# Two loads of 4 KB rows or one load of 8 KB rows for each half of four experts' weights

## The chip, the cores and the metric

The kernel runs on one core of a Trainium2 chip. The metric is the time on the device in microseconds (us), the median of several runs. The profile comes from one further execution, taken by the hardware profiler.

## The reference, cut to what matters

The program is a network block with RWKV-7 and mLSTM mixing, then a mixture of experts, and then a second block (gated linear attention, windowed attention, two MLPs). The change lies in the mixture of experts. A router gives each of 256 tokens one of four groups of experts and, in it, two of eight experts. All weights are float32.

```python
def per_sequence(args):                              # xs: 256 tokens x 1024; cw: weight of each expert
    xs, cw = args
    hg = jnp.einsum('sd,edf->sef', xs, w_gate)       # w_gate, w_up: 32 experts x 1024 x 256
    hu = jnp.einsum('sd,edf->sef', xs, w_up)
    act = jax.nn.silu(hg) * hu * cw[..., None]
    return jnp.einsum('sef,efd->sd', act, w_down)    # w_down: 32 experts x 256 x 1024
```

## The kernel before, in words

The kernel doesn't compute every expert for every token. It gathers up to 32 tokens for each expert, and works on four experts (a quad) at a time: the 128 columns or rows of TensorE are four blocks of 32. The list `ITEMS` has twelve items in a fixed order: eight of kind "main", the eight quads, and four of kind "over", which take what didn't fit into an expert's 32 places. "main" items are 0, 1, 2, 4, 6, 8, 9 and 11, "over" items 3, 5, 7 and 10. In the text, g, u and d with the number of an item mean its gate, up and down weights, so u9 is the up half of item 9.

A half (gate or up) of a quad is 4 MB: 32 KB in each of 128 partitions, 8 KB for each expert. In HBM these 8 KB (8 rows of 256 numbers) lie in a row. Halves take turns in three homes, `HOME_OF[n] = n % 3`: two in `ring` (called `gu_w`), the third in `arena` as four areas `third_gu`. Down weights (4 MB for a quad) have a home in `arena`, except for items 5 and 11, which use a home of the halves.

**Who loads.** SyncE (SP) issues the loads of the main items in the order of the list `LOADS`, "g1 u1 g2 d1 u2 d2 g4 u4 d4 g6 u6 d6 g8 u8 g9 d8 u9 d9 g11 u11 d11". Item 0 is loaded earlier. Before a half it waits until TensorE has finished the half that was in this home (`half_freed`, semaphore `t_gu`); before a down load, until the item before is done with the down home (`t_dn`). All these loads go through one queue, q1, in which the 16 DMA engines find them one behind the other. Behind them on SP's list are the weights of the second block (L881).

**Indirect loads.** GpSimd (POOL) issues the loads of the over items: for each of the three parts (gate, up, down) four indirect loads, one for each place in the quad, in which each of 128 partitions picks a row of 8 KB by an index (`over_half_in` L732, `over_down_in` L744). An index beyond the table moves nothing. These go through another queue, q0, and they are issued whether or not an expert is overfull.

**Who waits.** TensorE runs, for an item i, `gate_up(i, 0)`, `gate_up(i, 1)`, `scatter(i - 1)`, `turn(i)`, `down(i)`, with the gathering of the next tokens at some of them; before or after an over item the halves of item i + 1 are put around `down(i)`. `gate_up` multiplies in 8 steps k of 128 rows, four matmuls of 32 columns a step (L2930), `down` (L2957) in two steps f. Before the change each half of a main item came as two loads, r = 0 with the rows of k = 0 to 3, and r = 1 with those of k = 4 to 7, with a semaphore each, and TensorE waited for them at k = 0 and k = 4. For an over item it waits for all four indirect loads of the half at k = 0, and `down` waits for all four of its part.

Of the kernel before, what the change touches and what calls it, by code (L numbers as in the profile page):

```python
# [20 lines left out]
P = 128  # L21
D = 1024
# [12 lines left out]
SLOT = 2048  # L35
# [3 lines left out]
QE = 4  # L39
# [9 lines left out]
HOME_OF = [n % HOMES for n in range(2 * NI)]  # L49
# [9 lines left out]
FILLS = {n: sum(1 for m in range(n) if HOME_OF[m] == HOME_OF[n] and ITEMS[m // 2][0] == "main") for n in range(2 * NI)}  # L59
# [111 lines left out]
def program(nc, A, out):  # L171
    ctx = ExitStack()
    with ctx:
# [3 lines left out]
        def sem(name):  # L177
            return ctx.enter_context(nc.semaphore(name))
# [23 lines left out]
        def area(kb, words):  # L202
            return arena[:, int(kb * KB):int(kb * KB) + words]
# [66 lines left out]
        t = {s: sem("t_" + s) for s in "n w m r i o q e bn bg bs bo l0 pn pp l1".split()}  # L270
# [65 lines left out]
        third_gu = (0, 8, 40, 16)  # L336
        gu_w = ring[:, :, :].rearrange("p (c e) n -> p c e n", c=2)
# [68 lines left out]

        moe_in = ring_in[0:6]
        over_in = [sem(f"over_in{i}") for i in range(3)]
        third_in = [sem(f"third_in{i}") for i in range(2)]
        ada2_in = [sem(f"ada2_in{i}") for i in range(2)]  # L410
        rt_in, par2_in, bias_out, bias_in, nrm_in, pool_in = (
            sem(n) for n in ("rt_in", "par2_in", "bias_out", "bias_in", "nrm_in", "pool_in"))
# [299 lines left out]
        def main_half_in(sp, i, half, blocks=range(QE)):  # L712
            q, n = ITEMS[i][1], 2 * i + half
            s_ = HOME_OF[n]
            if n >= HOMES:
                half_freed(sp, n)
            w = A[("moe_w_gate", "moe_w_up")[half]][0][QE * q:QE * q + QE].rearrange("e (p r t) n -> p e r (t n)", p=P, r=2)
            for r in range(2):
                if s_ < 2:
                    sp.dma_start(gu_w[:, s_, :, D * r:D * r + D], w[:, :, r, :]).then_inc(moe_in[2 * s_ + r], 16)  # L720
                else:
                    for b in blocks:
                        sp.dma_start(area(third_gu[b] + 4 * r, D), w[:, b, r, :]).then_inc(third_in[r], 16)

        def over_half_in(pool, i, half):
            o, n = ITEMS[i][1], 2 * i + half
# [18 lines left out]
                                        in_offset=bass.IndirectOffsetOnAxis(ap=pick_i[:, QE * o + b:QE * o + b + 1], axis=0),  # L745
                                        bounds_check=NE * P - 1, oob_is_err=False).then_inc(over_in[2], 16)

        def half_landed(pe, i, half, r):
            kind, o = ITEMS[i]
            n = 2 * i + half  # L750
            if kind == "over":
                pe.wait_ge(over_in[half], 16 * QE * (o + 1))
            elif HOME_OF[n] < 2:
                c = 2 * HOME_OF[n] + r
                pe.wait_ge(moe_in[c], len(range(c, len(stream), RING)) * 16 + 16 * (FILLS[n] + 1))
            else:
                pe.wait_ge(third_in[r], 16 * QE * (FILLS[n] + 1))

        def down_landed(pe, i, f):
            kind, n = ITEMS[i]  # L760
# [1753 lines left out]
        def _(pe):  # L2514
# [29 lines left out]
            c = Counter(pe, t["w"])  # L2544
# [53 lines left out]
            for h in range(4):  # L2598
                ins = nc.tensor.matmul(ps[:, 2 + h // 2, (h % 2) * 256:(h % 2) * 256 + 256], sel4[:, h, :], mrow[0:4, 5, :],
                                       start=True, stop=True)  # L2600
# [13 lines left out]
            for tt in range(TT):  # L2614
                for h in range(4):
                    parts = [(0, 0)] if tt == 0 else [(0, 128), (1, 256)]
                    for i, (s_, o) in enumerate(parts):
                        nc.tensor.matmul(ps[:, tt, P * h:P * h + P], mz[:, h, o:o + P], vm[:, s_, P * h:P * h + P],
                                         start=i == 0, stop=i == len(parts) - 1)
                    for i, (s_, o) in enumerate(parts):  # L2620
                        ins = nc.tensor.matmul(ps[:, 2, 4 * tt + h:4 * tt + h + 1], mz[:, h, o:o + P], ones[:, 0:1],
                                               start=i == 0, stop=i == len(parts) - 1)
# [34 lines left out]
            c = Counter(pe, t["r"])  # L2657
# [6 lines left out]
            for i in range(4):  # L2664
                for j in range(2):
                    o, rows = (i % 2) * 256, slice(64 * j, 64 * j + 64)
                    ins = nc.tensor.matmul(ps[:, 2 * j + i // 2, o:o + 256], wup[rows, j, P * i:P * i + P], u[rows, 12, :],
                                           start=True, stop=True)
# [3 lines left out]
            for i in range(4):  # L2672
                ins = nc.tensor.matmul(ps[:, 6 + i // 2, (i % 2) * 256:(i % 2) * 256 + 256], headblk[:, :], sq[:, i, :],
                                       start=True, stop=True)
# [42 lines left out]
            c = Counter(pe, t["i"])  # L2717
# [79 lines left out]
            for ch in range(NC):  # L2797
                r0, tt = CH * (ch % 2), ch // 2
                rows, toks = slice(r0, r0 + CH), slice(CH * ch, CH * ch + CH)
                if ch:  # L2800
                    pe.wait_ge(v["s"], 5 * ch)
                    for i in range(4):
                        ins = nc.tensor.matmul(ps[rows, 0, P * i:P * i + P], ar[:, i, 0, toks], state[:, ch, i, :],
                                               start=True, stop=True)
# [8 lines left out]
                if ch < NC - 1:  # L2813
                    pe.wait_ge(a["s"], ch + 1)
                    for i in range(4):
# [3 lines left out]
                                               start=False, stop=True)  # L2819
# [6 lines left out]
            c = Counter(pe, t["o"])  # L2826
# [36 lines left out]
            c = Counter(pe, t["e"])  # L2863
# [50 lines left out]
            def gate_up(i, half):  # L2914
                if i == 0:
                    pe.wait_ge(a_gv, 5)
                elif i == 1:
                    pe.wait_ge(v_fin, 1 + FIN[2, 0])
                elif half == 0:
                    pe.wait_ge(v_turn, 3 * i - 3)  # L2920
                home = HOME_OF[2 * i + half]
                for k in range(KT):
                    if k % 4 == 0:
                        half_landed(pe, i, half, k // 4)
                        pe.wait_ge(a_hg, 2 * (i // 2) + k // 4 + 1)
                        pe.wait_ge(v_hg, 2 * (i // 2) + k // 4 + 1)
                    for j in range(QE):
                        rows = slice(CAPQ * j, CAPQ * j + CAPQ)
                        w = gu_w[:, home, j, :] if home < 2 else area(third_gu[j], SLOT)
                        ins = nc.tensor.matmul(ps[rows, 4 + i % 2, FE * half:FE * half + FE],  # L2930
                                               hT[:, k, P * (i % 2) + CAPQ * j:P * (i % 2) + CAPQ * j + CAPQ],
                                               w[:, FE * k:FE * k + FE], start=k == 0, stop=k == KT - 1, skip_group_check=True)
                ins.then_inc(t_gu, 1)
# [259 lines left out]
            for k in range(KT):  # L3193
                o = P * (k % 4)
                nc.tensor.matmul(ps[:, 6 + k // 4, o:o + P], xn[:, 0, P * k:P * k + P], band0[:, k // 2, 1, :],
                                 start=True, stop=False, skip_group_check=True)
            pe.wait_ge(v["pn"], STEP["pn.xn1"])
            for k in range(KT):
                o = P * (k % 4)
# [69 lines left out]
```

## Time and profile before

| | before |
|---|---|
| median of 3 runs | 1148.15 us |
| lowest and highest run | 1147.33 and 1155.24 us |
| span of the profiled execution, first to last instruction | 1147.8 us |
| its own time | not listed beside the span; the median is 0.35 us above the span |
| TensorE busy in the span | 1020.4 us, 89% |
| stretch 345 to 577 us (the experts), TensorE busy | 197.26 of 232 us |

Times of the rows are in us from the start of the span. A busy TensorE in such rows is a modelled time, and idle time before an instruction is given with what ended it.

### The profile page before, as it was taken

The page shows a single profiled execution, that of the slowest core. Times are in us where ns is not written, and L with a number is a line of the kernel's source. Part 1 is how long each engine was busy: PE and PEld are TensorE (multiplying, and loading weights), DVE is VectorE, ACT ScalarE, POOL GpSimd, SP SyncE. Part 2 cuts the span into 40 slices and gives each one's busy share as a digit, 9 for nine tenths or more (in the row PEclk, how much of TensorE's full clock was granted, in tenths as well). Part 3 has the DMA queues.
Part 4 walks back from the last instruction along what each step waited for, and adds up shares of the span by engine and source line. Part 5 has one row for each costly group of instructions (what it writes and reads, how often), then busy time and mean ns, then how long its engine had stood idle before and what let it go on. Part 6 is the DMA issues. An engine that isn't in the chain of part 4 may idle for free.

```text
span 1147.8 us, 17783 instructions
## 1 busy us (share of the span) xinstructions
PE 1020.4 (89%) x7356; PEld 761.6 (66%) x7356; DVE 597.0 (52%) x804; ACT 363.0 (32%) x512; POOL 173.6 (15%) x248
## 2 busy tenths in 40 slices
PE   5899969899958789797959998699999998999997
PEld 1689827877424455454427877588888876888886
DVE  0377683556362323232266765466667567543443
ACT  1221042221211111111123134455454355634532
POOL 7402031000120132312112050011111100000000
PEclk9999986989969999899979998899999999999999
DMA  9976875323889999999999722345786671445620
GB/s 331 366 264 236 295 299 213 122 112 133 313 341 376 405 399 377 394 359 400 404 358 319 269 78 111 127 167 212 286 301 223 236 261 54 167 146 208 231 92 37
DMA packets 114009, 287.58 MB, mean 251 GB/s; under 512 B 16318, under 2 KB 42246, under 8 KB 113938
## 3 DMA queue, kind: packets, MB, share of 16 engines
q1 hardware_dynamic: 95442, 247.01, 58.1%
q10 hardware_dynamic: 6544, 25.18, 5.6%
q0 software_dynamic: 11952, 14.38, 4.1%
q8 instruction: 52, 0.85, 0.3%
q14 instruction: 19, 0.16, 0.0%
HBM read 335.79 MB, written 2.62 MB: 295 GB/s over the span
## 4 chain that ended last, share of the span: by engine, by line
PE 76%; DMA 9%; DVE 7%; ACT 3%; issue 2%; SPq 2%; POOL 0%; DVEq 0%; ACTq 0%; POOLq 0%
PE ps L665 32%; PE ps L2930 5%; PE ps L2564 5%; PE ps L2957 3%; PE ps L3038 3%; PE ps L2566 3%; PE ps L2909 2%; PE ps L3040 2%; PE ps L2853 2%; DMA arena<-in_ada_w_dram 2%; DMA ring<-in_moe_w_up_dram 2%; PE ps L2742 2%; DMA ring<-in_ada_w_dram 2%; PE ps L2642 2%; PE ps L2972 1%
## 5 line engine op out<-in xcount | busy, mean ns | idle before, releaser
L670 DVE TENSOR_TENSOR ring_parts<-ring,arena_parts 128x2048 fp32r<-128x2048 f32 x68 | 153.4, 2285 | 43.4 <-ACT arena_parts L1250 39.7
L665 PE MATMUL ps<-arena_parts,macc_parts 128*128 128x512 f32 x512 | 165.9, 396 | 0.0
L665 PE MATMUL ps<-arena_parts,gate_parts 128*128 128x512 f32 x288 | 114.5, 398 | 6.8 <-DVE hT_parts L670 5.5
L665 PE MATMUL ps<-ring_parts,gate_parts 128*128 128x512 f32 x288 | 113.5, 394 | 0.0
L665 PE MATMUL ps<-arena_parts,hT_parts 128*128 128x512 f32 x288 | 113.3, 394 | 0.0
L665 PEld LDWEIGHTS ps<-arena_parts,macc_parts 128*128 128x128 f32 x512 | 96.2, 188 | 20.3 <-issue 0.8
L665 PE MATMUL ps<-ring_parts,macc_parts 128*128 128x512 f32 x256 | 99.8, 390 | 0.0
L1250 ACT CAST arena_parts<-ring 128x2048 fp32r<-128x2048 f32 x32 | 60.4, 1908 | 79.5 <-DMA ring<-in_mlp_w_dram 48.8
L665 PEld LDWEIGHTS ps<-arena_parts,gate_parts 128*128 128x128 f32 x288 | 55.0, 191 | 20.2 <-DVE hT_parts L670 7.2
L2564 PE MATMUL ps<-hT,ring 128*128 128x256 f32 x288 | 63.2, 380 | 1.4 <-DVE hT L654 1.4
L2253 DVE SCALAR_TENSOR_TENSOR macc_parts<-ps,small,macc_parts 128x512 fp32r<-128x512 f32 x24 | 16.9, 746 | 90.8 <-ACT macc_parts L1625 90.8
L665 PEld LDWEIGHTS ps<-arena_parts,hT_parts 128*128 128x128 f32 x288 | 54.9, 191 | 11.7
L665 PEld LDWEIGHTS ps<-ring_parts,gate_parts 128*128 128x128 f32 x288 | 54.9, 191 | 11.3
L1230 ACT CAST arena_parts<-ring 128x2048 fp32r<-128x2048 f32 x32 | 60.3, 1912 | 6.6 <-DMA ring<-in_mlp_w_dram 6.6
L2564 PEld LDWEIGHTS ps<-hT,ring 128*128 128x128 f32 x288 | 54.5, 190 | 9.3 <-issue 1.9
L2930 PE MATMUL ps<-ring,hT 128*32 128x256 f32 x1024 | 58.2, 380 | 1.8 <-DMA ring<-in_moe_w_up_dram 1.8
L2957 PE MATMUL ps<-arena,gate 128*32 128x512 f32 x352 | 43.5, 633 | 14.1 <-DMA arena<-in_moe_w_down_dram 7.8
L670 DVE TENSOR_TENSOR macc_parts<-ps,macc_parts 128x512 fp32r<-128x512 f32 x32 | 22.1, 689 | 62.7 <-ACT macc_parts L1274 62.7
L665 PEld LDWEIGHTS ps<-ring_parts,macc_parts 128*128 128x128 f32 x256 | 48.2, 188 | 9.3
L2930 PEld LDWEIGHTS ps<-ring,hT 128*32 128x32 f32 x1024 | 33.4, 110 | 26.9 <-issue 5.6
L1625 ACT ACTIVATE macc_parts<-ps,small 128x512 fp32r<-128x512 f32 x24 | 15.2, 684 | 114.0 <-PE ps L2957 114.0
L1215 ACT ACTIVATE arena<-ps 128x512 f32<-128x512 f32 x32 | 19.1, 598 | 90.2 <-PE ps L665 90.2
(610 smaller groups left out, 1714.1 us busy)
## 6 DMA issues: line engine op xcount, KB each, us to landing
ring<-in_mlp_w_dram SPq DMA_DIRECT2D x40, 1024.0 KB, 8.0
ring<-in_ada_w_dram SPq DMA_DIRECT2D x28, 1024.0 KB, 8.0
arena<-in_moe_w_down_dram SPq DMA_DIRECT2D x14, 2048.0 KB, 18.2
ring<-in_moe_w_gate_dram SPq DMA_DIRECT2D x12, 2048.0 KB, 16.2
ring<-in_mlp_w_dram ACTq DMA_DIRECT2D x24, 1024.0 KB, 7.1
ring<-in_moe_w_up_dram SPq DMA_DIRECT2D x10, 2048.0 KB, 17.1
arena<-in_ada_w_dram SPq DMA_DIRECT2D x17, 1024.0 KB, 9.0
ring<-in_w_in_dram SPq DMA_DIRECT2D x13, 1024.0 KB, 6.4
```

The costliest lines, as they stand in the source:

```text
L665: ins = nc.tensor.matmul(o, l, r, start=start and i == 0, stop=stop and i == 2, skip_group_check=True)
L670: return eng.tensor_tensor(lo, x, hi.bitcast(F32), ALU.subtract)
L1230: nc.scalar.copy(mlp_hi[s_], ring[:, s_, :]).then_inc(a_w2, 1)
L1250: nc.scalar.copy(mlp_hi[s_], ring[:, s_, :]).then_inc(a_w1, 1)
L2564: ins = nc.tensor.matmul(o, w[:, k, P * j:P * j + P], hT[:, k, :], start=k == 0, stop=k == KT - 1)
L2566: ins = nc.tensor.matmul(o, hT[:, k, P * j:P * j + P], w[:, k, :], start=k == 0, stop=k == KT - 1)
L2642: ins = nc.tensor.matmul(ps[quad, gv_bank[vec], :], c2_b[:, 2 * q + r, :], gv_home[n][:, D * r + 512 * h:D * r + 512 * h + 512], start=q = ...
L2742: return nc.tensor.matmul(o, lhs[rows, gi, hh], rhs[rows, gi, hh], start=True, stop=True)
L2853: ins = nc.tensor.matmul(ps[:, 4 + j, :], hT[:, k, P * (j // 2):P * (j // 2) + P], w, start=k == 0, stop=k == KT - 1)
L2930: ins = nc.tensor.matmul(ps[rows, 4 + i % 2, FE * half:FE * half + FE], hT[:, k, P * (i % 2) + CAPQ * j:P * (i % 2) + CAPQ * j + CAPQ], w[ ...
L2957: ins = nc.tensor.matmul(ps[rows, 6 + h, :], tb[:, P * f + CAPQ * j:P * f + CAPQ * j + CAPQ], down_row(i, j)[:, D * f + 512 * h:D * f + 51 ...
L3038: ins = nc.tensor.matmul(o, w[:, k, P * j:P * j + P], hT[:, k, :], start=k == 0, stop=k == KT - 1)
```

## The change

A half of a main item is one load: for each partition and expert one row of 8 KB where there were two of 4 KB. For the third home it is four loads, one for each expert, where there were eight. The bytes and the order of the loads stay. TensorE waits for the whole half at k = 0, and for no load at k = 4. The loads of down weights (rows of 4 KB) and POOL's indirect loads stay as they are. The last lines of the diff concern a flag of eight matmuls of the second block; their number, order and operands stay.

```diff
-            w = A[("moe_w_gate", "moe_w_up")[half]][0][QE * q:QE * q + QE].rearrange("e (p r t) n -> p e r (t n)", p=P, r=2)
-            for r in range(2):
-                if s_ < 2:
-                    sp.dma_start(gu_w[:, s_, :, D * r:D * r + D], w[:, :, r, :]).then_inc(moe_in[2 * s_ + r], 16)
-                else:
-                    for b in blocks:
-                        sp.dma_start(area(third_gu[b] + 4 * r, D), w[:, b, r, :]).then_inc(third_in[r], 16)
+            w = A[("moe_w_gate", "moe_w_up")[half]][0][QE * q:QE * q + QE].rearrange("e (p t) n -> p e (t n)", p=P)
+            if s_ < 2:
+                sp.dma_start(gu_w[:, s_, :, :], w).then_inc(moe_in[2 * s_], 16)
+            else:
+                for b in blocks:
+                    sp.dma_start(area(third_gu[b], SLOT), w[:, b, :]).then_inc(third_in[0], 16)
...
-        def half_landed(pe, i, half, r):
+        def half_landed(pe, i, half):
...
                 for k in range(KT):
+                    if k == 0:
+                        half_landed(pe, i, half)
                     if k % 4 == 0:
-                        half_landed(pe, i, half, k // 4)
                         pe.wait_ge(a_hg, 2 * (i // 2) + k // 4 + 1)
                         pe.wait_ge(v_hg, 2 * (i // 2) + k // 4 + 1)
...
-                                 start=True, stop=False, skip_group_check=True)
+                                 start=k % 4 == 0, stop=False, skip_group_check=True)
```

On SP, the loads g11, u11 and d11 at the end of the experts stand before the change as

```order
L720 DMA ring<-in_moe_w_gate_dram 128x4x1024 x2
L723 DMA arena<-in_moe_w_up_dram 128x1024 x8
L785 DMA wup<-in_final_norm_w_dram 128x1024
L704 DMA ring<-in_moe_w_down_dram 128x4x1024 x2
L881 DMA ring<-in_attn_w_in_dram 128x8x256 x8
```

and now, all line numbers one lower, as

```order
L719 DMA ring<-in_moe_w_gate_dram 128x4x2048
L722 DMA arena<-in_moe_w_up_dram 128x2048 x4
L784 DMA wup<-in_final_norm_w_dram 128x1024
L704 DMA ring<-in_moe_w_down_dram 128x4x1024 x2
L880 DMA ring<-in_attn_w_in_dram 128x8x256 x8
```

The order is the same; the gate and up loads are half as many with rows of 2048 numbers in place of 1024.

## Rows read from the trace of the kernel before

**Rows 1.** The page: its first line, and the DMA engines' busy tenths in 40 slices

```profile
span 1147.8 us, 17783 instructions
...
DMA  9976875323889999999999722345786671445620
```

**Rows 2.** The experts as one window: span, busy us (instructions), clock, DMA share, GB/s

```profile
345.00:577.00 232.00, 197.26 (x2324) 116.18 (x2321) 68.16 (x137) 32.02 (x59) 49.29 (x48) 0.96 1.01 389
```

**Rows 3.** The chain that ended last: start us, us, what; POOL's indirect loads of u5

```profile
441.97 0.99 POOL arena L732
...
443.26 8.24 DMA arena<-in_moe_w_up_dram,early
```

**Rows 4.** TensorE's timeline: start, us, instruction, [idle before it <- what ended the idle time]

```profile
404.97 2.99 PE L2930 MATMUL ps<-arena,hT 128*32 128x256 f32 x32 [4.10 <-DMA arena<-in_moe_w_up_dram]
...
431.43 3.64 PE L2957 MATMUL ps<-arena,gate 128*32 128x512 f32 x32 [1.29 <-DVE hT L2216]
...
467.27 3.62 PE L2957 MATMUL ps<-arena,gate 128*32 128x512 f32 x32
...
483.12 5.85 PE L2930 MATMUL ps<-arena,hT 128*32 128x256 f32 x64 [6.28 <-issue]
...
505.79 3.64 PE L2957 MATMUL ps<-arena,gate 128*32 128x512 f32 x32 [1.29 <-DVE hT L2216]
...
525.57 3.38 PE L2957 MATMUL ps<-arena,gate 128*32 128x512 f32 x16 [3.29 <-DMA arena<-in_moe_w_down_dram]
...
535.92 1.93 PE L2930 MATMUL ps<-ring,hT 128*32 128x256 f32 x32 [1.79 <-DMA ring<-in_moe_w_up_dram]
...
565.49 5.34 PE L2957 MATMUL ps<-arena,gate 128*32 128x512 f32 x32 [2.44 <-DMA arena<-in_moe_w_down_dram,early]
```

**Rows 5.** POOL: its last indirect load of d3, d5, g7, d7, d10; L732's and L744's time to landing

```profile
423.24 0.99 POOL L744 DMA_INDIRECT arena<-in_moe_w_down_dram,early  x1 [0.30 <-issue]
...
459.91 0.99 POOL L744 DMA_INDIRECT arena<-in_moe_w_down_dram,early  x1 [0.30 <-issue]
...
476.14 0.99 POOL L732 DMA_INDIRECT arena<-in_moe_w_gate_dram,early  x1 [0.30 <-issue]
...
497.60 0.99 POOL L744 DMA_INDIRECT arena<-in_moe_w_down_dram,early  x1 [0.30 <-issue]
...
558.22 0.99 POOL L744 DMA_INDIRECT arena<-in_moe_w_down_dram,early  x1 [0.30 <-issue]
...
DMA to landing us min/median/max: 6.1/7.0/8.8
...
DMA to landing us min/median/max: 6.4/7.3/7.9
```

**Rows 6.** DMA packets: windows 376:380, 586:592; by queue 558.5:564.3 (d10), 806.8:807.6

```profile
DMA packets 407, 1.63 MB, mean 407 GB/s; under 512 B 13, under 2 KB 13, under 8 KB 406
...
DMA packets 2059, 2.09 MB, mean 349 GB/s; under 512 B 31, under 2 KB 2058, under 8 KB 2058
...
q1 hardware_dynamic: 622, 2.25, 98.8%
q0 software_dynamic: 571, 0.00, 5.9%
...
q0 software_dynamic: 59, 0.20, 64.6%
q1 hardware_dynamic: 57, 0.12, 39.9%
```

**Rows 7.** SP's issues (start, us until issued): u4, g6, d6, g9

```profile
414.68 3.01 SPq L720 DMA_DIRECT2D ring<-in_moe_w_up_dram  x2
...
442.03 0.92 SPq L720 DMA_DIRECT2D ring<-in_moe_w_gate_dram  x2
...
449.84 9.98 SPq L704 DMA_DIRECT2D arena<-in_moe_w_down_dram  x2
...
495.91 1.78 SPq L720 DMA_DIRECT2D ring<-in_moe_w_gate_dram  x2
```

More of the change, by code:

```diff
@@ L408, in program @@
         over_in = [sem(f"over_in{i}") for i in range(3)]
-        third_in = [sem(f"third_in{i}") for i in range(2)]
+        third_in = [sem("third_in")]
         ada2_in = [sem(f"ada2_in{i}") for i in range(2)]
@@ L753, in half_landed @@
             elif HOME_OF[n] < 2:
-                c = 2 * HOME_OF[n] + r
+                c = 2 * HOME_OF[n]
                 pe.wait_ge(moe_in[c], len(range(c, len(stream), RING)) * 16 + 16 * (FILLS[n] + 1))
             else:
-                pe.wait_ge(third_in[r], 16 * QE * (FILLS[n] + 1))
+                pe.wait_ge(third_in[0], 16 * QE * (FILLS[n] + 1))
         def down_landed(pe, i, f):
```

## The prediction

> **What bounds the kernel now.** I read the page first, for the stage: in slices 10 to 22 the DMA engines are busy nine tenths or more [rows 1]. Then the stretch of the experts as one window: 232 us, DMA share 1.01, 389 GB/s, and TensorE busy 197 us of it [rows 2]. So the queue and TensorE are both nearly full, and neither number tells what a change is worth. For that I read TensorE's timeline, wait by wait, and what released each. Its waits for main halves are two: 4.10 us for the second part of u2 and 1.79 us for that of u9; one is for a down load (3.29 us for d8) [rows 4]. The others come from POOL's indirect loads of the over items: g7 is awaited for 6.28 us (the row says "issue"; the last load of g7 was issued at 476.14 and 7.0 us later is 483.1, just when TensorE goes on), and d10 for 2.44 us [rows 4, 5]. The chain runs through u5 as well: issued at 443.26, landed 8.24 us later at 451.50, where TensorE takes it up at once [rows 3]. d3, d5 and d7 are no waits yet, but by their last issue and the median of 7.3 us they land at about 430.5, 467.2 and 504.9, and TensorE starts on them at 431.43, 467.27 and 505.79: 0.9, 0.1 and 0.9 us to spare [rows 4, 5]. Six of the twelve indirect parts are thus late already or within a microsecond of it.
>
> Why do these loads take so long, although they move nothing? While d10's four loads drain, q0 passed 571 packets with no data in 5.8 us and q1 passed 622 [rows 6]. On 16 engines these are 36 packets of q0 each (four loads of 8 rows and a semaphore), one every 162 ns. That is the time of one 4 KB packet of q1: the engines serve the two queues packet by packet in turn. Elsewhere in the kernel, with 4 KB packets in q0 and 2 KB packets in q1, the counts are 59 and 57 while the shares of time are 64.6% and 39.9% [rows 6]: the turn is a packet, whatever its size.
>
> **What the change costs and gives, part by part.** *The packet.* q1's rate is 407 GB/s with 4 KB packets and 349 with 1 KB packets [rows 6]. On 16 engines that is 161 ns and 46.9 ns a packet: 38.0 ns for a KB and 8.9 ns fixed. A packet of 8 KB has no row in this trace; by these two it would take 313 ns, where two of 4 KB take 322: 2.8% less. The bounds are 5.5% less (no overhead left) and nothing less; a packet that is slower than two halves isn't excluded, but no row points to one.
>
> The Trainium skill, "DMA: Bandwidth & Descriptors", section "Why small descriptors are slow (HBM only)", gives some 3 cycles of overhead a packet with beats of 32 bytes, from which I estimate 1.1% less; the sum below would lose about 1 us of its gains by it.
>
> *The turn.* If the 8 KB row is one packet, an indirect row waits 313 + 9 ns for its turn instead of 162, as long as gate or up halves are in front in q1. A group of four then drains in 36 x 0.322 = 11.6 us, not 5.8. Down loads keep 4 KB packets, so it depends on what SP has put into the queue; SP's issues tell [rows 7]. d3 drains behind g4 and u4 (issued from 414.68): the whole 5.8 us more, less 0.9 to spare, 4.9. u5 drains behind d4 and then g6 (issued at 442.03): about half, 2.9. d5 drains behind u6 and d6 (SP is busy issuing d6 from 449.84 to 459.82): about half, less 0.1, 2.8. g7 drains behind the rest of d6 and g8: half again, 2.9, and all of it late, since TensorE waits there now. d7 drains behind u8 and g9 (495.91): 5.8 less 0.9, 4.9. d10 drains behind g11 and u11: between 0 and 5.8. By then TensorE would be later against the queue, and g11 mostly gone, so I take 1. The sum is 19.4 us. u3, g5, u7, g10 and u10 I cost at nothing: they are issued while TensorE has other work before them; where that cover goes, one costs up to the same 5.8. Behind the waiting matmuls on TensorE stand the whole item, and for them wait POOL (the next group, by `t_gu` or `t_dn`), SP (the next half) and the evacuations by ScalarE and VectorE, so a delay is not made up on another engine. What holds it in check is that q1 can run empty while TensorE waits; then q0 drains without hindrance.
>
> *The wait for the whole half.* It costs only where TensorE waits between the two parts: u2 and u9 [rows 4]. There 32 more matmuls come after the landing, 1.9 us by the row at 535.92. Against it u2 lands earlier by 2.8% of the 41 us that g1, u1, g2 and u2 take (16.8 MB at 407 GB/s), 1.2 us, and u9 by 2.8% of 31 us (u8, g9, u9), 0.9 us. Net 0.7 and 1.0, together 1.7. If the longer idle time drops the clock (0.96 granted on average over the stretch, [rows 2]), it is more: after 4.10 us idle 32 matmuls took 2.99, after 6.28 us idle 64 took 5.85 [rows 4]. That is an upper end of some 2 us for each.
>
> *What is given back.* Where TensorE comes later, it finds d8 and u9 landed sooner after its arrival: at most the 3.29 and 1.79 us idle there, 5.1. But d8 is issued only when down(7) has freed its home, so it moves with TensorE; it gains only by a shorter queue in front. I take 4.
>
> *Instructions of SP.* Half as many gate and up issues of about 0.5 us (0.92 for two, [rows 7]); SP is ahead of a full queue at nearly all of them, so nothing. The flag of the eight matmuls in the second block changes neither their number nor their size: nothing.
>
> Sum: 19.4 + 1.7 - 4 = 17.1 us slower. The span is 1147.8 and the median 1148.15 us, so nothing is scaled; behind the experts TensorE's normalisation and projections follow one another and hide none of it. **Forecast: 1165 us**, with 1157 to 1172 as its own range (half of the turn's cost, or all of the clock's and d10's).
>
> **The rivals.** *The row stays two packets.* If the DMA engines cut an 8 KB row into pieces of 4 KB, the turn stays 162 ns and the rate 407 GB/s, and only the wait for the whole half is left: 2 x 1.9 = 3.8, 1152 us. For it speaks that q1's packets average 4 KB at most in the rows [rows 6]; against it that no load there has a longer row. The Trainium skill, same page, section "SWDGE vs HWDGE vs iDMA", calls a packet 4096 B or less preferably and the boundary at which an engine changes queues, which would be this case; no row here shows a packet held to it.
>
> *The turn isn't doubled.* The 8 KB packet comes, but q0 gets more than one turn for it. Then the 2.8% at u2, u9 and d8 stand against the later matmuls: 1.7 less about 1.7 of d8's wait, 1148 us. Against it: one for one with unequal packets [rows 6].
>
> *Faster.* The stage follows the queue: fourteen halves, 58.7 MB at 401 to 407 GB/s, take about 145 us, and 2.8% of it is 4.1 us, 1144 us. It decides where TensorE's waits are all for q1. Against it: only three of the waits are, and being faster by over 1% would take 8% on the packets, where the fixed part is 8.9 of 161 ns.
>
> *Worse.* The packet gives no rate (322 ns), d10 costs its 5.8, the clock drops at u2 and u9 and after the new waits: 17.1 + 4.8 + 4 = 26, 1174 us.
>
> **How the numbers follow.** Forecast 0.60, two packets 0.18, turn not doubled 0.09, faster 0.05, worse 0.08. 1% (11.5 us) is about what a measurement of this kernel can tell from no change. Slower by over 1%: 0.60 less 0.05 for its low end, plus 0.08, 0.63; faster by over 1%: 0.04; within: 0.33. The range reaches from the two-packet case to the top of the forecast, 1150 to 1172, and leaves out about 2 in 10.
>
> **What would show it.** In the changed profile q1 should have some 8,000 packets of 8 KB, 313 ns each, and q0 a packet for each of them: indirect loads to landing 9 to 13 us in place of 7. TensorE should wait for d3, u5, g7 and d7, several microseconds each, and at u2 and u9 for the whole half with 64 matmuls behind it. The stretch of the experts should be 17 us longer, and the rest of the kernel unchanged. If no packet is above 4 KB, the forecast is wrong and the first rival right; if there are and the landing stays at 7 us, the second.

## The result, and the profile after

| | before | after |
|---|---|---|
| median | 1149.01 us (1147.33 to 1155.24, 4 runs) | 1166.86 us (1163.96 to 1168.8, 4 runs) |
| span of the profiled execution | 1147.8 us | 1166.1 us (its time 1167.81) |
| TensorE at the matmuls just ahead of the experts' first gathering (L2642, L2641) | 338.32 | 336.84 |
| TensorE at the second block (L684) | 595.14 | 607.33 |
| from there to the end of the span | 552.7 | 558.8 |

The ratio is 1.0154 with a 95% interval from 1.0116 to 1.0191: 17.9 us slower by the medians, where 17 were forecast. The table already suggests that they don't all lie where the prediction put them: in this pair of profiles the stretch of the experts, from L2642 to L684, is 270.5 us instead of 256.8, 13.7 more, and the rest, which was to be unchanged, has 6.1 more. How far one pair can be trusted is told under the experiments.

The page of the kernel after, its first line and the DMA engines' tenths, answers to [rows 1]:

```profile
span 1166.1 us, 17752 instructions
...
DMA  9976875234889989789999713166687680545620
```

Counted from one, slices 13 to 22 stood at nine tenths in the kernel before (the prediction's "10 to 22" takes in a 3 and two of 8). Now slices 15, 17 and 18 stand at 8, 7 and 8. The window of the experts, with the columns of [rows 2], shows the same in numbers: 245 us instead of 232, DMA share 0.94 instead of 1.01, 368 GB/s instead of 389.

```profile
344.00:589.00 245.00, 201.09 (x2336) 118.97 (x2334) 71.02 (x143) 32.08 (x59) 49.27 (x48) 0.93 0.94 368
```

**The packet and the turn.** DMA packets of the kernel after between 425 and 429 us, while POOL's groups of item 3 drain behind g4 and u4, all and by queue:

```profile
DMA packets 398, 1.63 MB, mean 408 GB/s; under 512 B 199, under 2 KB 199, under 8 KB 199
...
q1 hardware_dynamic: 199, 1.63, 98.4%
q0 software_dynamic: 199, 0.00, 3.1%
```

199 packets of q1 are 1.63 MB, 8 KB each, and q0 has as many. Sixteen engines for 4 us are 64 us, so a turn takes 322 ns, as was worked out from [rows 6] (there 162). The row of 8 KB is one packet. In the whole program 8263 packets are of 8 KB or more, where there were 71 (105321 packets, 97058 of them under 8 KB, by the page; before 114009 and 113938); the prediction named some 8,000. The Trainium skill, "DMA: Bandwidth & Descriptors", section "Queues, rings and completion order", says that an engine drains a packet of typically 9 to 17 descriptors from a queue before it switches; here the queues changed row by row: 199 to 199, and in the six half microseconds from 425 to 428 us 24, 29, 21, 28, 23 and 26 packets of q1 against 24, 29, 23, 26, 24 and 25 of q0.

The landing times of POOL's loads from their issue (L731 gate and up, L743 down), which answer to the last two rows of [rows 5], and four pieces of the chain that ended last: the last loads of d3, u5, d5 and d7 (start us, us until landed).

```profile
DMA to landing us min/median/max: 2.5/7.3/11.9
...
DMA to landing us min/median/max: 7.1/8.8/11.9
```

```profile
422.38 9.88 DMA arena<-in_moe_w_down_dram,early
...
444.22 10.86 DMA arena<-in_moe_w_up_dram,early
...
463.48 8.90 DMA arena<-in_moe_w_down_dram,early
...
505.57 11.94 DMA arena<-in_moe_w_down_dram,early
```

All four last loads are slower than the medians of before (7.0 and 7.3) and stand on the chain, where [rows 3] had u5 already, at 8.24 us. The full 5.8 us more appears in none of them, and the medians of all loads rose only to 7.3 and 8.8, where 9 to 13 were named.

**The waits.** TensorE's timeline of the kernel after, in the form of [rows 4]: u2, d3, u5, d5, g7, d7, g8, d8, u9, d10, and the first work of the second block; below it the second block, and three that [rows 4] lacks, d1, g8 and the first part of d8, in the kernel before.

```profile
401.55 6.12 PE L2930 MATMUL ps<-arena,hT 128*32 128x256 f32 x64 [4.51 <-DMA arena<-in_moe_w_up_dram]
...
432.39 3.64 PE L2957 MATMUL ps<-arena,gate 128*32 128x512 f32 x32 [3.12 <-DMA arena<-in_moe_w_down_dram,early]
...
455.12 3.66 PE L2930 MATMUL ps<-arena,hT 128*32 128x256 f32 x64 [2.67 <-DMA arena<-in_moe_w_up_dram,early]
...
472.52 3.64 PE L2957 MATMUL ps<-arena,gate 128*32 128x512 f32 x32 [1.51 <-DMA arena<-in_moe_w_down_dram,early]
...
491.32 5.61 PE L2930 MATMUL ps<-arena,hT 128*32 128x256 f32 x64 [9.22 <-issue]
...
517.65 6.09 PE L2957 MATMUL ps<-arena,gate 128*32 128x512 f32 x32 [5.20 <-DMA arena<-in_moe_w_down_dram,early]
523.55 3.64 PE L2930 MATMUL ps<-ring,hT 128*32 128x256 f32 x64
...
533.65 3.64 PE L2957 MATMUL ps<-arena,gate 128*32 128x512 f32 x32 [0.52 <-DVE gate L2242]
...
545.49 5.83 PE L2930 MATMUL ps<-ring,hT 128*32 128x256 f32 x64 [4.75 <-DMA ring<-in_moe_w_up_dram]
...
579.07 3.64 PE L2957 MATMUL ps<-arena,gate 128*32 128x512 f32 x32 [2.56 <-DMA arena<-in_moe_w_down_dram,early]
...
607.33 3.65 PE L684 MATMUL ps<-ident,arena 128*128 128x128 f32 x16 [10.63 <-DVE arena L2289]
```

```profile
393.76 1.92 PE L2957 MATMUL ps<-arena,gate 128*32 128x512 f32 x16 [2.93 <-DMA arena<-in_moe_w_down_dram]
...
509.22 3.66 PE L2930 MATMUL ps<-ring,hT 128*32 128x256 f32 x64
...
520.36 1.92 PE L2957 MATMUL ps<-arena,gate 128*32 128x512 f32 x16 [1.53 <-DMA arena<-in_moe_w_down_dram]
...
595.14 3.65 PE L684 MATMUL ps<-ident,arena 128*128 128x128 f32 x16 [10.63 <-DVE arena L2290]
```

d3, u5, d5 and d7 are awaited for a DMA, the wait for g7 has grown from 6.28 to 9.22, and u2 and u9 have all 64 matmuls behind their landing. The wait for d8 is gone. The prediction counted one wait for a down load, d8's 3.29 us; the kernel before has three, 2.93 us for d1 and 1.53 and 3.29 for the two parts of d8, so five of its waits are for q1 and not three. Laid against [rows 3, 4], the lateness of TensorE grows like this: end of u2 -0.3 us, d3 +1.0, u5 +3.6, d5 +5.2, g7 +8.2, d7 +11.9, end of d8 +8.3, end of u9 +13.5, end of d10 +11.9, L684 +12.2.

**The queue falls behind too.** The same 150 us, 395 to 545, first of the kernel before, then of the kernel after: the DMA engines' tenths in slices of 3.75 us, and the packets.

```profile
DMA  9999999999799999999999998699999999999999
...
DMA packets 20577, 58.00 MB, mean 387 GB/s; under 512 B 6461, under 2 KB 6461, under 8 KB 20563
```

```profile
DMA  9999999994299999999999389805999991999999
...
DMA packets 14051, 52.70 MB, mean 351 GB/s; under 512 B 5523, under 2 KB 5523, under 8 KB 9743
```

In the kernel after the engines stand nearly idle four times, each time behind one of the new or longer waits (d3, d5, g7, d7): TensorE frees a home late, SP issues the next load late, and q1 has nothing. 5.3 MB less are moved; at 407 GB/s these are 13.0 us, nearly as much as the experts have become longer.

**The second block.** One window of each kernel at the same place of the program, first before, then after (columns as in [rows 2]; the eighth number is the granted clock):

```profile
660.00:715.00 55.00, 47.65 (x282) 41.43 (x281) 36.58 (x46) 23.89 (x40) 15.74 (x23) 0.91 0.26 99
```

```profile
671.00:732.00 61.00, 54.80 (x275) 48.28 (x274) 36.22 (x45) 23.90 (x40) 16.01 (x23) 0.75 0.23 86
```

Nearly the same matmuls (282 and 275) occupy TensorE for 7 us more, at a granted clock of 0.75 in place of 0.91 on average. The experts' last matmuls were done some 75 us before the windows begin.

### The profile page after: what moved, and what is told of

Its sections match the earlier page's. It is cut to its first block, busy times and chain, and to the rows that moved or that the text cites. A ratio compares the mean times of both kernels' runs of the same rounds, so it can differ in the third digit from the quotient of the medians.

```text
span 1166.1 us, 17752 instructions
## 1 busy us (share of the span) xinstructions
PE 1030.9 (88%) x7356; PEld 772.0 (66%) x7356; DVE 598.0 (51%) x804; ACT 363.0 (31%) x512; POOL 173.9 (15%) x248
## 2 busy tenths in 40 slices
DMA packets 105321, 287.58 MB, mean 247 GB/s; under 512 B 15822, under 2 KB 41750, under 8 KB 97058
## 4 chain that ended last, share of the span: by engine, by line
PE 73%; DMA 10%; DVE 8%; ACT 3%; issue 3%; SPq 1%; POOL 1%; DVEq 0%; POOLq 0%; ACTq 0%
PE ps L665 31%; PE ps L2563 5%; PE ps L2930 5%; PE ps L3038 3%; DMA arena<-in_moe_w_down_dram,early 3%; PE ps L2957 3%; PE ps L2565 2%; PE ps L3040 2%; PE ps L2852 2%; DMA arena<-in_moe_w_up_dram 2%; PE ps L2741 2%; DMA ring<-in_ada_w_dram 2%; DMA ring<-in_moe_w_up_dram 2%; DMA ring<-in_moe_w_down_dram 1%; PE ps L1366 1%
## 5 line engine op out<-in xcount | busy, mean ns | idle before, releaser
L2563 PE MATMUL ps<-hT,ring 128*128 128x256 f32 x288 | 66.2, 392 | 1.4 <-DVE hT L654 1.4
L2930 PE MATMUL ps<-arena,hT 128*32 128x256 f32 x512 | 33.7, 421 | 18.7 <-issue 9.2
```

Source lines behind the costliest of these rows:

```text
L2563: ins = nc.tensor.matmul(o, w[:, k, P * j:P * j + P], hT[:, k, :], start=k == 0, stop=k == KT - 1)
```

## Experiments

Times are medians, and ratios those to the kernel before on the same chip in the same series (e1 to e4, e5 to e8, e9 to e11; the kernel after has the result's, with 1149.01). The last two columns are read from one profiled execution of each kernel: from L2642 ahead of the first gathering to L684 (or the lines that stand for them), and from there to the end of the span.

| kernel | time, runs | ratio, 95% interval | experts | rest |
|---|---|---|---|---|
| before | 1148.58, 1147.64, 1147.56 in the three series | 1 | 256.8 | 552.7 |
| after | 1166.86, 4 | 1.0154, 1.0116 to 1.0191 | 270.5 | 558.8 |
| e1_wait_only | 1156.69, 6 | 1.0066, 1.0034 to 1.0098 | 258.7 | 552.5 |
| e2_two_loads_8k | 1163.48, 4 | 1.0117, 1.0079 to 1.0154 | 268.9 | 558.7 |
| e3_before_no_indirect | 1146.24, 10 | 0.9975, 0.995 to 0.9999 | 252.7 | 551.4 |
| e4_after_no_indirect | 1146.15, 10 | 0.9979, 0.9951 to 1.0007 | 247.3 | 560.5 |
| e5_rows_2k | 1160.06, 7 | 1.0101, 1.0061 to 1.0141 | 262.4 | 560.5 |
| e6_flag | 1148.87, 10 | 0.9996, 0.9958 to 1.0033 | 253.8 | 555.9 |
| e7_after_old_flag | 1168.61, 4 | 1.016, 1.0076 to 1.0245 | 270.7 | 558.8 |
| e8_indirect_halves | 1187.15, 4 | 1.0331, 1.0274 to 1.0389 | 291.5 | 558.7 |
| e9_after_half_rows | 1147.02, 10 | 0.998, 0.9953 to 1.0007 | 256.0 | 556.0 |
| e10_before_2us_later | 1152.21, 10 | 1.0053, 1.0024 to 1.0082 | 257.2 | 560.4 |
| e11_before_12us_later | 1160.59, 4 | 1.015, 1.0097 to 1.0203 | 268.0 | 554.6 |

Four of these kernels run the experts of the kernel before unchanged: before, e6, and e10 and e11 less the 2.5 and 12.6 us of delay that they add at the end of the stretch. Their experts take 256.8, 253.8, 254.7 and 255.4 us, so a difference of 3 us between two profiles says nothing. Their mean is 255.2; that of the three kernels with 8 KB rows and full indirect loads (after, e2, e7) is 270.0, some 15 us more. The rest takes 552.7 to 560.4 us in the four, 555.9 on average, and 558.7 to 558.8 in the three.

The theory: an indirect row of q0 waits for one packet of q1, so 8 KB rows double what a group of indirect loads takes. The first rival: the wait for the whole half. The second: the larger load itself, or the rate of larger packets.

**The wait alone.** The kernel before with its 4 KB rows and two loads, both awaited at k = 0.

```diff
+                    if k == 0:
+                        for r in range(2):
+                            half_landed(pe, i, half, r)
                     if k % 4 == 0:
-                        half_landed(pe, i, half, k // 4)
```

> The kernel before with one edit: TensorE waits for both 2 MB loads of a half at k = 0; rows and packets stay at 4 KB. Theory of the turn (an indirect row waits for one packet of the weights' queue, and 8 KB packets double that): only the wait for the whole half is left, two places of about 1.9 us, so about +4 us over the kernel before (+2 to +6), indirect loads to landing 7 us as before, and no new waits for the indirect loads of d3, u5, d5, d7. Rival (the wait for the whole half is the cost): +12 us or more at the end of the experts, as in the changed kernel.

0.66% slower, or 7.6 us (by the interval 3.9 to 11.3): above the 2 to 6 that the theory gave and below the rival's 12. The profiled execution, the shortest of its six, has only 1.9 us more in the experts. In its timeline, u2 and u9:

```profile
400.88 5.35 PE L2932 MATMUL ps<-arena,hT 128*32 128x256 f32 x64 [4.10 <-issue]
...
532.95 3.66 PE L2932 MATMUL ps<-ring,hT 128*32 128x256 f32 x64 [2.29 <-issue]
```

Both are the waits that were forecast, and u2 ran its 64 matmuls partly at the lower clock (5.35 us; 3.66 at the full one). The mean granted clock of its six runs is 0.931 to 0.941, that of the 21 runs of the kernel before in this series 0.934 to 0.947, and the shorter runs have the higher clock. That the rest of the 7.6 us is the clock is thus likely, and not shown; the wait alone may cost up to these 7.6 us where q0 has all its rows.

**The load or the packet.** 8 KB rows and the wait for the whole half, but two loads of two experts each for the homes in the ring.

```diff
-                sp.dma_start(gu_w[:, s_, :, :], w).then_inc(moe_in[2 * s_], 16)
+                for r in range(2):
+                    sp.dma_start(gu_w[:, s_, 2 * r:2 * r + 2, :], w[:, 2 * r:2 * r + 2, :]).then_inc(moe_in[2 * s_ + r], 16)
...
```

> The changed kernel, but a half for the two homes in the ring comes as two loads of two experts each with rows of 8 KB, so every load is 2 MB as before the change; TensorE waits for the whole half. Theory of the turn: the packet decides and not the load, so the same as the changed kernel within 4 us (about 1166), with indirect loads to landing at 7 to 12 us. Rival (one large load behind one semaphore is the cost): back to about 1153.

1163.48 us; its interval overlaps that of the kernel after widely, and its experts take 268.9 us, with waits of 8.94 us for g7 and 5.02 for d7. The number of loads plays no part that is seen here.

**Without the second queue.** In the kernel before (e3) and in the kernel after (e4) POOL issues none of its 48 indirect loads, and nobody waits for them; what doesn't fit into an expert's 32 places would be lost.

```diff
...
-                    over_half_in(pool, i, 0)
-                    over_half_in(pool, i, 1)
-                    over_down_in(pool, i)
+                    pass
```

> The kernel before without the 48 indirect loads of the over items and without the waits for them; the over items multiply whatever weights lie in their homes. Theory of the turn: the waits for g7 and d10 go (6.3 and 2.4 us), some of it comes back as waits for the main loads: 4 to 8 us faster than the kernel before. This is the base for the next kernel.

> The changed kernel without the indirect loads and the waits for them, as in the kernel before this one. Theory of the turn: without a second queue nothing waits for a turn, so 8 KB rows cost only the wait for the whole half less 2.8% of the queue's time: within 4 us of the 4 KB kernel without indirect loads (-3 to +4). Rival (the wait for the whole half, or 8 KB packets by themselves, are the cost): 12 us or more above it.

The two are equal, 1146.24 and 1146.15. Without q0 the larger rows and the wait for the whole half cost nothing that these intervals of some 3 us show, and both rivals fall as what makes the loss by itself. The indirect loads were worth only 2.3 us to the kernel before, less than the 4 to 8 expected: their waits gone, d8 is awaited for longer. The longest wait for d8, in e3 and then in e4:

```profile
514.44 3.64 PE L2954 MATMUL ps<-arena,gate 128*32 128x512 f32 x16 [6.48 <-DMA arena<-in_moe_w_down_dram]
```

```profile
506.22 3.64 PE L2954 MATMUL ps<-arena,gate 128*32 128x512 f32 x16 [3.19 <-DMA arena<-in_moe_w_down_dram]
```

With q0 away the stage follows q1, and with 8 KB rows the experts are 5.4 us shorter in the one profile of each (247.3 and 252.7). The rest of e4 takes 9.1 us more, and the gain isn't seen in the time.

**Smaller rows.** The kernel before with rows of 2 KB, four loads a half.

```diff
-            w = A[("moe_w_gate", "moe_w_up")[half]][0][QE * q:QE * q + QE].rearrange("e (p r t) n -> p e r (t n)", p=P, r=2)
-            for r in range(2):
+            w = A[("moe_w_gate", "moe_w_up")[half]][0][QE * q:QE * q + QE].rearrange("e (p r t) n -> p e r (t n)", p=P, r=4)
+            for r in range(4):
...
```

> The kernel before with gate and up rows of 2 KB, a half in four loads, and TensorE waiting twice a half as before. Turn theory (an indirect row waits for one packet of q1, whatever its size): a 2 KB packet takes some 84 ns (between the 46.9 ns of 1 KB and the 161 of 4 KB), a group of 36 rows is through in 36 x 0.093 = 3.4 us, so POOL's issuing (5.2 us for four) sets the landing: a median of 5 to 6 us where it was 7.3. TensorE's waits for indirect parts get shorter by 1 to 2 us each (g7, d10), the queue gets some 4% slower (u2, d8, u9 later by 1 to 1.6 us each). Time 1146 to 1152, within 1% of before. Rival (the landing hangs on the bytes in front, not on the packets): landings stay at 7 us or get longer with the slower queue, and only the rate counts: 1151 to 1155.

1160.06 us: the expected time was missed by 8. The mechanism is there on both sides. Landings got shorter, medians of 6.7 (L732) and 6.5 us (L744), and so did the waits for g7 and d10, 5.62 and 1.41 us ([rows 4]: 6.28 and 2.44). The slower queue took more than that. The down loads are awaited for longer, d1 and d8 for 5.85 and 5.55 us (before 2.93 and 4.82), and d11, which the kernel before did not wait for, for 1.93 and 3.12 (the first line is d1's second part, the others are d11):

```profile
393.02 3.42 PE L2957 MATMUL ps<-arena,gate 128*32 128x512 f32 x16 [3.20 <-DMA arena<-in_moe_w_down_dram]
...
575.98 1.92 PE L2957 MATMUL ps<-ring,gate 128*32 128x512 f32 x16 [1.93 <-DMA ring<-in_moe_w_down_dram]
...
581.02 3.29 PE L2957 MATMUL ps<-ring,gate 128*32 128x512 f32 x16 [3.12 <-DMA ring<-in_moe_w_down_dram]
```

The experts take 5.6 us more than in the profile of before. The other 7.8 us lie behind the experts, where the rows are the same.

**The flag.** The kernel before with the flag of the kernel after (e6), and the kernel after with the flag of before (e7).

```diff
-                                 start=True, stop=False, skip_group_check=True)
+                                 start=k % 4 == 0, stop=False, skip_group_check=True)
```

> The kernel before with the flag of the eight matmuls of the second block alone. I expect no difference: ratio 1.000, the interval over 1, at most 3 us either way, and the experts' stretch as before. Rival: the flag has to do with the 6 us that TensorE of the kernel after loses at a lower granted clock between 671 and 732 us; then this kernel shows that long stretch at the low clock and is some 6 us slower.

> The kernel after with the flag as before. The turn theory gives the time of the kernel after, 1163 to 1169, indirect loads landing 11.9 us after issue, and the experts 11 to 14 us longer than before. If the lower clock of the second block belongs to the flag, 6 us less (1158 to 1162) and no stretch of 20 us at half the clock behind 700 us; if it is a matter of where the clock's changes fall, it may be there or not.

1148.87 and 1168.61 us: the flag does nothing that is seen. e7 repeats the profile of the kernel after, 270.7 us for the experts and 558.8 for the rest.

**More rows in q0.** The kernel before, each indirect load split into two of 4 KB rows.

```diff
-                pool.indirect_dma_start(out=home, out_offset=None, in_=rows,
+                for r in range(2):
+                    pool.indirect_dma_start(out=home[:, D * r:D * r + D], out_offset=None, in_=rows,
...
```

> The kernel before, with 4 KB rows and two waits a half, but each indirect load of POOL in two of half the row, so that a group has 72 rows in q0 and not 36 (the second half of a row would be taken from a wrong place for an overfull expert; none occurs with these inputs, and nothing is moved). Turn theory: 72 x 0.162 = 11.7 us for a group, the landing that the 8 KB rows gave with 36, by other means; POOL issues eight loads in some 10.4 us. TensorE waits for d3, u5, g7, d7 and d10 as in the kernel after, main halves as before: 1158 to 1166. Rival (the time of the kernel after comes from the whole-half wait and the larger packets of q1, and a later indirect landing is hidden): 1148 to 1152.

1187.15 us, 21 above the upper end of what was expected. It was not a clean dose: POOL needs 1.3 us for each load, so the eighth of d7 is issued 9.5 us behind the first, where in the kernel before the fourth [rows 5] came 4.4 us behind a first at 493.22, and the rows wait on top of that.

```profile
516.46 0.99 POOL L746 DMA_INDIRECT arena<-in_moe_w_down_dram,early  x1 [4.60 <-PE ps L2959]
...
526.00 0.99 POOL L746 DMA_INDIRECT arena<-in_moe_w_down_dram,early  x1 [0.30 <-issue]
```

It shows that later indirect landings alone, with 4 KB rows, make this kernel slower, but not by how much for each microsecond.

**Fewer rows in q0.** The kernel after, complete, with indirect loads for 64 partitions, so with 20 rows and semaphores an engine in a group and not 36. POOL issues as many loads.

```diff
-                pool.indirect_dma_start(out=home, out_offset=None, in_=rows,
-                                        in_offset=bass.IndirectOffsetOnAxis(ap=pick_i[:, QE * o + b:QE * o + b + 1], axis=0),
+                pool.indirect_dma_start(out=home[0:64], out_offset=None, in_=rows,
+                                        in_offset=bass.IndirectOffsetOnAxis(ap=pick_i[0:64, QE * o + b:QE * o + b + 1], axis=0),
...
```

> The kernel after, 8 KB rows and the wait for the whole half included, but each indirect load of POOL for 64 of the 128 partitions only (an overfull expert would lack half of its weights; none occurs with these inputs, and nothing is moved). The number of POOL's loads and their issuing stay; a group has 20 packets an engine in q0 (four loads of 4 rows and a semaphore) and not 36. Turn theory: a group is through in 20 x 0.322 = 6.4 us where the kernel after needs 11.6 and the kernel before 5.8, so d3, u5, d5, g7, d7 and d10 are awaited about as in the kernel before: 1148 to 1155. Rival (it is the number of loads or the wait of TensorE for whole halves, not the rows in q0): as the kernel after, 1160 to 1168.

1147.02 us: the whole loss of the kernel after is gone, with its 8 KB rows and whole-half waits in place. Landing times of L731 and L743, and the starts of d3, g7 and u9:

```profile
DMA to landing us min/median/max: 5.2/6.3/8.3
...
DMA to landing us min/median/max: 6.2/7.0/8.5
```

```profile
426.41 3.64 PE L2957 MATMUL ps<-arena,gate 128*32 128x512 f32 x32 [1.29 <-DVE hT L2215]
...
478.53 6.19 PE L2930 MATMUL ps<-arena,hT 128*32 128x256 f32 x64 [6.93 <-issue]
...
528.88 6.61 PE L2930 MATMUL ps<-ring,hT 128*32 128x256 f32 x64 [4.49 <-DMA ring<-in_moe_w_up_dram]
```

d3 is no wait any more, and g7 is awaited about as long as in [rows 4]. The whole half of u9 is still awaited for 4.49 us, and yet the experts take 256.0 us, as with 4 KB rows. With e4 this settles the cause in the stage: the number of rows in q0 times the turn.

**The clock of the second block.** The kernel before, with one VectorE operation ahead of the second block made n more times for the second half of the tokens (2 in e10, 10 in e11).

```diff
+                for r in range(2 * tt):
+                    nc.vector.tensor_tensor(xn[:, tt, :], x_sb[:, tt, :], nrm_b, ALU.mult).then_inc(late, 1)
+                    dve.wait_ge(late, r + 1)
                 c.link(nc.vector.tensor_tensor(xn[:, tt, :], x_sb[:, tt, :], nrm_b, ALU.mult))
```

> The kernel before, with one VectorE operation on the chain between the experts and the second block made three times and not once, so that the second block begins 2.6 us later and nothing else changes. If the time lost at the lower granted clock in the second block depends on where in the program the clock changes fall, it can go either way: 1151 (2.6 us alone) or 1157 to 1160 with the long stretch at half the clock behind the start of the second block. If it belongs to the loads of the experts, no long stretch and 1151.

> The same with the operation made eleven times, so that the second block begins 13 us later, as late as in the kernel after. If coming later makes the clock of the second block fall: 1161 for the 13 us and 6 to 8 us more, 1167 to 1169, and a stretch of 20 us at half the clock. If not: 1161.

TensorE's wait ahead of the second block is 13.15 us in e10 and 23.22 in e11, 10.63 before: 2.5 and 12.6 us later. The medians are 4.7 and 13.0 us above those of before: three of the four runs of e11 show the delay and little more (the fourth took 1167.8 us), while the runs of e10 lie apart, four at 1147.6 to 1148.7 us with a mean granted clock of 0.941 to 0.943, three at 1152.1 to 1153.7 with 0.937 to 0.941, and three at 1157.4 to 1158.1 with 0.931 to 0.933. The profiled execution is one of the last three. Windows of the second block as above, e10 and then e11:

```profile
660.00:715.00 55.00, 48.80 (x254) 43.13 (x253) 36.69 (x45) 23.87 (x40) 15.84 (x23) 0.77 0.27 101
```

```profile
669.00:724.00 55.00, 47.40 (x274) 41.38 (x273) 36.82 (x46) 23.88 (x40) 15.74 (x23) 0.88 0.27 100
```

In this execution, with the loads of before and 2.5 us of delay, the window shows 0.77 and the rest 7.7 us more; with 12.6 us of delay, 0.88 and 1.9 more. So the long rest belongs neither to 8 KB rows (e5, e8 and e10 have 558.7 to 560.5 us with rows of 2 and 4 KB) nor to being late by a certain amount. The Trainium skill, "TensorE: Matmul & The Clock Gate", section "What's actually happening", says that the clock is decided in a window that runs freely, whatever the kernel's start; that the runs of one kernel, e10, lie 10 us apart, the longest with the lowest clock, agrees with it, though no run here shows where the window lies.

## Why the prediction was right in its sum, and where its steps were off

**The packet: right.** 8 KB in one packet; with q0's row a turn of 322 ns. The rival of two 4 KB packets is refuted. The Trainium skill, "DMA: Bandwidth & Descriptors", section "SWDGE vs HWDGE vs iDMA", gives 4096 B or less as the preferred packet where it describes what GpSimd builds; these loads, issued by SP, were not held to it.

**The turn: right as a mechanism, too large as a sum.** e9 and e4 show it from two sides: with fewer rows in q0 or with none the loss is gone. The sum for d3, u5, d5, g7 and d7 was 4.9 + 2.9 + 2.8 + 2.9 + 4.9 = 18.4 us, and the lateness grew there by 1.3 + 2.6 + 1.6 + 3.0 + 3.7 = 12.2. u5 and g7 came out as estimated; d5 and d7 were 1.2 too large each, and d3 3.6. The last loads of d3 and d7, which were given the full 5.8 us, landed 9.88 and 11.94 us after issue, 2.6 and 4.6 above the 7.3 of before. At d3 q1 ran nearly empty while the group drained. Packets from 428.5 to 431.5 us:

```profile
q1 hardware_dynamic: 86, 0.58, 47.0%
q0 software_dynamic: 796, 0.00, 15.1%
```

What the prediction named as holding the cost in check, an empty q1, was in no term of it. Why d5 and d7 fell short is not shown. d10 was put at 1 us and its wait cost 0.1, 2.56 us in place of 2.44.

**The wait for the whole half: right at u2, too small at u9.** u2's end is 0.3 us early, 0.7 late were expected. Its 64 matmuls end 6.1 us after the landing, where 32 took 2.99, but the landing itself was 3.4 us earlier (401.50 and 404.93), 2.2 more than was expected from the packets; SP had issued g1 1.9 us earlier in this execution, so the good fit at u2 may be partly luck. u9 was put at 1.0 and d8 with u9 at -4 for what is given back; together -3.0. From d7 to the end of d8 3.5 us were given back. But u9 then cost 5.1. SP issued u9 as follows, before and after:

```profile
512.93 4.08 SPq L720 DMA_DIRECT2D ring<-in_moe_w_up_dram  x2
```

```profile
527.25 0.37 SPq L719 DMA_DIRECT2D ring<-in_moe_w_up_dram  x1
```

It is issued 14.3 us later, right behind the matmuls of g8, whose home it takes: these end 14.3 us later too (523.55 + 3.64 and 509.22 + 3.66), because d7 began 11.9 us late and its matmuls took 6.09 us in place of 3.64. The step that failed is the one that let TensorE find u9 "landed sooner after its arrival": the prediction saw for d8 that a home freed late delays the load by as much, and not for u9. By the tenths above q1 was nearly empty for a while between. The lower clock came on top: 5.83 us for 64 matmuls that take 3.66 at the full clock.

**"The rest of the kernel unchanged": off by 6.1 us in the profiled pair.** It is the granted clock of the second block. The terms of the experts gave 17.1; measured are -0.3 for u2, 12.2 for d3 to d7, 1.6 for d8 and u9, -1.6 for d10, whose matmuls the kernel before ran partly at the lower clock (5.34 us, now 3.64), and 0.3 behind it, 12.2 in all from the span's start. With 6.1 behind the experts that makes the 18.3 of the pair, so the pair met the total because two errors of some 5 and 6 us went against each other, and that is luck. Over all profiles of the table the experts come nearer to the forecast, some 15 of the 17 us, and the rest differs by 2.9 on average, within what kernels with 4 KB rows show among themselves. What stays open is why every profile of the kernels with 8 KB rows and full indirect loads (after, e2, e7) has a long rest, while those of the experts of before have short and long ones; with one profile each this may be chance or a position that this lateness always meets.

**The faster rival** had a true core: without q0 the experts are 5.4 us shorter with 8 KB rows in one profile each, where 4.1 had been worked out; the times of e3 and e4 don't show it. It needs a stage that waits for q1 alone.

## What to carry to other kernels

Where two DMA queues are busy at once, ask of a larger row what it does to the other queue: here each empty row waited for one packet, so count rows times the packet of the neighbour (36 x 322 ns here), and see who waits for the last. Work out a delayed wait once around its whole loop, engine, freed buffer, next issue, since a queue that falls idle in between doesn't give the time back. And before a difference of half a per cent is put down to an edit, look at the granted clock in stretches which the edit doesn't touch.

## What was not expected of the hardware

A load with 8 KB in a row goes as one packet of 8 KB (199 in 1.63 MB), and an index beyond the table, which moves nothing, still takes a turn of its own (199 turns in 4 us). Making the experts' rows smaller or larger than 4 KB cost time in both directions here, 1.0101 with 2 KB and 1.0154 with 8 KB, though with 2 KB more than half of it lies behind the experts in the profile. And in one execution with 2.5 us of delay and no other change the same stretch had a granted clock of 0.77 in place of 0.91, and the rest of the kernel took 7.7 us more; four of the ten runs of that kernel show no such loss.
